# Up projection of an encoder block in groups of 512 columns, two units up and two units down in turn

### Which function is being tuned?

```python
u = _rmsnorm(h, mlp_norm_w[layer])
a = jnp.square(jax.nn.relu(jnp.einsum('bsd,df->bsf', u, w_up[layer])))
h = h + jnp.einsum('bsf,fd->bsd', a, w_down[layer])
```

### What was edited?

The up projection is done in groups of 512 columns. A panel holds 512 columns of half of the 8 k tiles, and two up units add into one bank. The activation tile has 512 columns, is filled after the second unit of a group, squared by ACT instead of DVE, and transposed by four transposes. The units go up, up, down, down. The calls that take the hidden tile into `aT` move from the up units to one unit after that at which its transposes are queued.

```diff
...
 UNITS += [("k", i) for i in range(2, 8)]
 UNITS += [("v", i) for i in range(5)] + [("o", 0), ("v", 5), ("v", 6), ("v", 7), ("mT", 1), ("v", 8), ("v", 9)]
 UNITS += [("wo", j) for j in range(4)] + [("up", 0), ("up", 1)]
-for _j in range(2, FFB):
-    UNITS += [("up", _j), ("dn", _j - 2)]
+for _j in range(2, FFB, 2):
+    UNITS += [("up", _j), ("up", _j + 1), ("dn", _j - 2), ("dn", _j - 1)]
 UNITS += [("dn", FFB - 2), ("dn", FFB - 1)]
 UNIT = {u: n for n, u in enumerate(UNITS)}
 PANEL_OF = {"g4": "wM", "oM": "wM", "g2": "w2", "g1": "w1", "om": "wm"}
...
     return PANEL_AT.get(panel_name(UNITS[u]))
+def opens(u):
+
+    return UNIT[("up", UNITS[u][1] - 1)] if UNITS[u][0] == "up" and UNITS[u][1] % 2 else u
+
+
+def closes(u):
+    return UNIT[("up", UNITS[u][1] + 1)] if UNITS[u][0] == "up" and UNITS[u][1] % 2 == 0 else u
+
+
+HIDDEN_AFTER = {UNIT[("up", 2 * m + 1)] + 1: m for m in range(FFB // 2)}
 LAST_UNIT = {panel_of(u): u for u in range(len(UNITS)) if panel_of(u) is not None}
 FIRST_UNIT = {panel_of(u): u for u in reversed(range(len(UNITS))) if panel_of(u) is not None}
...
-BANKED = [u for u in range(len(UNITS)) if UNITS[u][0] != "dn"]
+BANKED = [u for u in range(len(UNITS)) if UNITS[u][0] != "dn" and opens(u) == u]
 FIRST_TURNED = UNIT[("hv", 2)]
...
     return (0, 1, 2, 4) if UNIT[("q", 1)] <= u < UNIT[("k", 0)] else range(3)
-BANK, BEFORE_IN_BANK = allot(BANKED, {u: u for u in BANKED}, banks_of)
+BANK, BEFORE_IN_BANK = allot(BANKED, {u: closes(u) for u in BANKED}, banks_of)
 def last_in_bank(b, before):
...
     move(hi, ("up", 0), ("wo", 0))
     move(hi, ("up", 1), ("wo", 0))
     move(hi, ("up", 2), ("wo", 1))
-    for panel, before in ((("dn", 0), ("up", 1)), (("up", 3), ("up", 1)), (("dn", 1), ("up", 2))):
+    for panel, before in ((("up", 3), ("up", 0)), (("dn", 0), ("up", 1)), (("dn", 1), ("up", 2))):
         move(hi, panel, before)
-    for panel, before in ((("wo", 2), ("v", 9)), (("wo", 3), ("v", 9)), (("up", 2), ("up", 0)), (("dn", 0), ("up", 1)),
-                          (("up", 3), ("up", 2)), (("dn", 1), ("dn", 0))):
+    for panel, before in ((("wo", 2), ("v", 9)), (("wo", 3), ("v", 9)), (("up", 2), ("up", 0)), (("up", 3), ("up", 1)),
+                          (("dn", 0), ("up", 2)), (("dn", 1), ("up", 3))):
         move(lo, panel, before)
     amid = {}
     for panel, within in ((("up", 0), ("wo", 0)), (("up", 1), ("wo", 3))):
...
         h_tok = over("h_tok", [P, D], w)
         uT = over("uT", [P, 2, KT, P], w, F32R)
         w = [pT_at, pT_end]
-        a_tok = over("a_tok", [P, 2, PC], w)
-        aT = over("aT", [P, 2, 2, PC], w, F32R)
+        a_tok = over("a_tok", [P, 512], w)
+        aT = over("aT", [P, 2, 2, 512], w, F32R)
         h_scratch = over("h_scratch", [P, PC], w)
         slot_at += [xg_at, xg_at + 4 * PANEL, xh_at, xh_at + 4 * PANEL, w[0], far_at]
         assert far_at + 4 * PANEL <= pT_at and w[0] + 4 * PANEL <= pT_end and 8 * PANEL <= 4 * KT * KEYS
...
         bank += [wide[:, 0, :], wide[:, 1, :]]
         def unit_bank(u):
-            return bank[BANK[u]]
+            return bank[BANK[opens(u)]]
         def mix_bank(i):
             return unit_bank(UNIT[("mT", 1)]) if i else bank[4]
...
                 act.activation(mixT[:, 0, 4 * i:4 * i + 4, :], mix_bank(i)[:, :].rearrange("p (k t) -> p k t", t=P),
                                ACT.Copy).then_inc(mixT_hi, 1)
-            def take_hidden(j):
-                act.wait_ge(aT_done, j + 1)
-                if j >= 2:
-                    act.wait_ge(*panel_freed(PANEL_AT[("dn", j - 2)]))
-                act.activation(aT[:, j % 2, 0, :], bank[6 + j % 2][:, 0:256], ACT.Copy).then_inc(aT_hi, 1)
+            def take_hidden(m):
+                act.wait_ge(aT_done, m + 1)
+                if m >= 2:
+                    act.wait_ge(*panel_freed(PANEL_AT[("dn", 2 * m - 3)]))
+                act.activation(aT[:, m % 2, 0, :], bank[6 + m % 2][:, :], ACT.Copy).then_inc(aT_hi, 1)
             act.dma_start(cst[:, C_NW:C_END], consts[:, C_NW:C_END]).then_inc(small_load, 16)
             act.preload_act_table_set("natural_log_exp_and_others")
...
                         act.wait_ge(h_sum_done, 1)
                         inverse_root(h_rs[:, 0:1], h_ssq[:, 0:1], h_rs_done, scale=1.0 / D)
                         act.wait_ge(h_rs_done, 1)
-                elif kind == "up":
+                if u - 1 in HIDDEN_AFTER:
+                    take_hidden(HIDDEN_AFTER[u - 1])
+                if kind == "up" and i % 2:
                     act.wait_ge(proj_done, u + 1)
-                    if i >= 2:
-                        act.wait_ge(aT_done, i - 1)
-                    act.activation(a_tok[:, i % 2, :], unit_bank(u)[:, 0:256], ACT.Relu, scale=h_rs[:, 0:1]).then_inc(act_freed, 1)
-                    if i >= 1:
-                        take_hidden(i - 1)
-                elif (kind, i) == ("dn", FFB - 3):
-                    take_hidden(FFB - 1)
+                    if i > 1:
+                        act.wait_ge(aT_done, i // 2)
+                    act.activation(a_tok[:, :], unit_bank(u)[:, :], ACT.Relu, scale=h_rs[:, 0:1]).then_inc(act_freed, 1)
+                    act.wait_ge(*freed(opens(u)))
+                    act.activation(a_tok[:, :], a_tok[:, :], ACT.Square).then_inc(a_sq_done, 1)
                 if u in MEAN_AFTER:
                     qk_root(MEAN_AFTER[u])
                 if u == SIGMOID_AFTER:
...
                     dve.scalar_tensor_tensor(uT[:, 1, k, :], bank[6 + i % 2][:, P * (k % 2):P * (k % 2) + P], mlp_w(k),
                                              uT[:, 0, k, :].bitcast(F32), ALU.mult, ALU.subtract).then_inc(uT_lo, 1)
-            def take_hidden(j):
-                dve.wait_ge(aT_hi, j + 1)
-                dve.tensor_tensor(aT[:, j % 2, 1, :], bank[6 + j % 2][:, 0:256], aT[:, j % 2, 0, :].bitcast(F32),
+            def take_hidden(m):
+                dve.wait_ge(aT_hi, m + 1)
+                dve.tensor_tensor(aT[:, m % 2, 1, :], bank[6 + m % 2][:, :], aT[:, m % 2, 0, :].bitcast(F32),
                                   ALU.subtract).then_inc(aT_lo, 1)
             dve.memset(warm[:, :], 0.0).then_inc(warm_ready, 1)
...
                         dve.tensor_reduce(h_ssq[:, 0:1], h_ssq[:, :], AX.X, ALU.add).then_inc(h_sum_done, 1)
                     for m in LO_AMID.get(u, ()):
                         split_lo(dve, m, w_lo_dve)
-                elif kind == "up":
-                    dve.wait_ge(*freed(u))
-                    a = a_tok[:, i % 2, :]
-                    dve.tensor_tensor(a, a, a, ALU.mult).then_inc(a_sq_done, 1)
-                    if i >= 1:
-                        take_hidden(i - 1)
-                elif (kind, i) == ("dn", FFB - 3):
-                    take_hidden(FFB - 1)
+                if u - 1 in HIDDEN_AFTER:
+                    take_hidden(HIDDEN_AFTER[u - 1])
                 if u in MEAN_AFTER:
                     qk_result(MEAN_AFTER[u])
                 if u == SIGMOID_AFTER:
...
                         output_share(u, 1)
                     ins = output_share(u, 0)
                 elif kind == "up":
-                    for k in range(KT):
-                        if (i, k) == (0, 4):
+                    for j in range(KT // 2):
+                        k = KT // 2 * (i % 2) + j
+                        if (i, j) == (0, 2):
                             turn_residual(3)
                         pe.wait_ge(uT_lo, k + 1)
-                        ins = product(b[:, 0:PC], [uT[:, x, k, :] for x in range(2)], panel(n, k, 0, PC), k == 0, k == KT - 1)
+                        ins = product(b[:, :], [uT[:, x, k, :] for x in range(2)], panel(n, 2 * j, 0, 512), k == 0, k == KT - 1)
                 else:
-                    pe.wait_ge(aT_lo, i + 1)
+                    pe.wait_ge(aT_lo, i // 2 + 1)
                     if i == 0:
                         pe.wait_ge(pT_act, NA_HEADS)
                     for half in range(2):
                         for f in range(2):
                             c = 1024 * f + 512 * half
                             w = [w_hi[HI_SLOT[n]][:, c:c + 512], w_lo[SLOT[n]][:, c:c + 512]]
-                            ins = product(bank[4 + half][:, :], [aT[:, i % 2, x, P * f:P * f + P] for x in range(2)], w,
+                            ins = product(bank[4 + half][:, :], [aT[:, i // 2 % 2, x, PC * (i % 2) + P * f:PC * (i % 2) + P * f + P] for x in range(2)], w,
                                           (i, f) == (0, 0), (i, f) == (FFB - 1, 1))
                         if (i, half) == (FFB - 1, 0):
                             ins.then_inc(half_done, 1)
...
                     ins = pe.transpose(bank[6 + j % 2][:, P * x:P * x + P], h_tok[:, 256 * j + P * x:256 * j + P * x + P], ident)
                 ins.then_inc(uT_done, 1)
-            def turn_hidden(j):
-                pe.wait_ge(a_sq_done, j + 1)
-                if j >= 2:
-                    pe.wait_ge(aT_lo, j - 1)
+            def turn_hidden(m):
```

(18 more changed lines are left out.)

### What did one profiled run look like?

One profiled execution on the slowest core, in us unless ns is written; L12 is line 12 of the kernel. 1 busy time (PEld: TensorE's weight loads), 2 busy tenths in 40 slices (PEclk: granted clock), 3 DMA queues, 4 the chain that ended last, 5 costly groups with the idle time before them and its releaser, 6 DMA issues. The chain is left out here.

```text
span 381.4 us, 6082 instructions; the slowest of 8 cores (373.5 to 381.4 us)
## 1 busy us (share of the span) xinstructions
PE 348.8 (91%) x2420; PEld 324.2 (85%) x2420; DVE 266.8 (70%) x330; ACT 228.3 (60%) x356; POOL 47.7 (13%) x32
## 2 busy tenths in 40 slices
PE   5868959979999995988999899999979999999996
PEld 1657859979999994988888799999979989989985
DVE  1789995962965044998999537414468999988971
ACT  2779229389864647946623545332577886776640
POOL 0479800000000029700000000000000000000000
PEclk9699989989999999899999999999798999999999
DMA  6998033213533099822401525405999999999801
GB/s 111 330 321 280 1 111 112 67 45 112 205 127 112 0 249 337 289 100 76 146 2 31 169 67 145 164 0 169 308 333 348 353 338 346 346 341 346 298 5 55
DMA packets 16379, 69.54 MB, mean 182 GB/s; under 512 B 1504, under 2 KB 6368, under 8 KB 9312
## 3 DMA queue, kind: packets, MB, share of 16 engines
q1 hardware_dynamic: 15344, 67.37, 53.1%
q10 hardware_dynamic: 1008, 1.80, 1.8%
HBM read 68.64 MB, written 0.52 MB: 181 GB/s over the span
## 5 line engine op out<-in xcount | busy, mean ns | idle before, releaser
L529 DVE TENSOR_TENSOR w_lo<-w_raw,w_hi 128x2048 fp32r<-128x2048 f32 x55 | 125.7, 2312 | 30.3 <-ACT w_hi L648 30.3
L648 ACT ACTIVATE w_hi<-w_raw 128x2048 fp32r<-128x2048 f32 x55 | 103.5, 1913 | 8.1 <-DMA w_raw<-panels 5.1
L1216 PE MATMUL bank<-w_hi,xg_hi 128*128 128x256 f32 x128 | 37.4, 292 | 2.2 <-DVE w_lo L529 2.2
L1216 PE MATMUL bank<-w_hi,uT 128*128 128x256 f32 x128 | 37.0, 289 | 2.2 <-DVE w_lo L529 1.7
L1217 PE MATMUL bank<-w_lo,xg_hi 128*128 128x256 f32 x128 | 37.0, 289 | 0.0
L1218 PE MATMUL bank<-w_hi,xg_lo 128*128 128x256 f32 x128 | 36.9, 288 | 0.0
L1218 PE MATMUL bank<-w_hi,uT 128*128 128x256 f32 x128 | 36.5, 285 | 0.0
L1217 PE MATMUL bank<-w_lo,uT 128*128 128x256 f32 x128 | 36.4, 284 | 0.0
L1216 PE MATMUL bank<-w_hi,xo_hi 128*128 128x256 f32 x96 | 28.7, 299 | 7.5 <-DVE w_lo L529 4.5
L1216 PE MATMUL bank<-xg_hi,w_hi 128*128 128x512 f32 (+1 forms) x64 | 23.5, 368 | 8.9 <-DVE xg_lo L936 4.7
L1217 PE MATMUL bank<-w_lo,xo_hi 128*128 128x256 f32 x96 | 27.9, 290 | 0.0
(11 more groups left out here) (207 smaller groups left out, 897.0 us busy)
## 6 DMA issues: line engine op xcount, KB each, us to landing
w_raw<-panels SPq DMA_DIRECT2D x55, 1024.0 KB, 12.6
xw_raw<-x_win SPq DMA_DIRECT2D x2, 1152.0 KB, 10.4
xg_raw<-x_oth SPq DMA_DIRECT2D x4, 512.0 KB, 10.2
bias<-na_bias ACTq DMA_DIRECT2D x6, 288.0 KB, 2.9
xg_raw<-x_oth SPq DMA_DIRECT2D x1, 1024.0 KB, 16.7
w_raw<-panels SPq DMA_DIRECT2D x3, 256.0 KB, 9.5
bias<-na_bias SPq DMA_DIRECT2D x2, 288.0 KB, 10.0
xg_raw<-x_oth SPq DMA_DIRECT2D x2, 256.0 KB, 8.2
```

The lines of the kernel that those rows point to most:

```text
L529: dve.tensor_tensor(w_lo[SLOT[n]][:, :], w_raw[SLOT[n]][:, :], w_hi[HI_SLOT[n]][:, :].bitcast(F32), ALU.subtract).then_inc(done, 1)
L648: act.activation(w_hi[HI_SLOT[n]][:, :], w_raw[SLOT[n]][:, :], ACT.Copy).then_inc(w_hi_done, 1)
L1216: pe.matmul(dst, a[0], b[0], start=first, stop=False)
```

### How long did it take before?

| | |
|---|---|
| median of three runs | 384.83 us |
| the profiled execution | 383.52 us |
| its span on the slowest core | 381.4 us |
| TensorE matmul (PE) busy | 348.8 us, 91% |
| VectorE (DVE) busy | 266.8 us, 70% |
| ScalarE (ACT) busy | 228.3 us, 60% |
| granted TensorE clock, median of the two dies | 0.966 and 0.963 |

### What was predicted before the run?

The prediction took TensorE to bound the MLP stage. A new 2.8 us idle at the first down unit, less 1.1 us gained by wider matmuls, made +1.7 us, so 386.5 us, with a range of 384.6 to 388.3.

### Faster or slower?

Change in run time: +0.82%.

With the change the kernel takes 387.93 us (median of four executions, 387.21 to 389.0) against 384.52 us before (four, 384.11 to 384.93): slower by 3.4 us between the medians, and by 3.2 us by the ratio of 1.0082, whose 95% interval is 1.0061 to 1.0104. The profiled execution took 387.97 us, its span on the slowest core is 386.1 us. PE is busy for 354.1 us, DVE for 261.2, ACT for 230.7.

A forecast was written before the change was run, and what follows sets the result against it.

The forecast's parts named there:

- six splits of 2.24 us and five copies of 1.85: First down unit: VectorE and ScalarE work ahead of the first hidden tile, making TensorE idle a new 2.8 us.
- That it doesn't repeat: Later unit pairs: about 11.5 us for some 9.7 us of work on either helper, so the idle doesn't recur.
- Sum: +2.8 - 1.1: MLP stage: 2.8 us new idle at the first down unit less 1.1 us from wider matmuls, +1.7 us.
- the gain of 1.1 us: Up units: 0.7 us from shorter matmuls over fifteen units, perhaps 0.4 from fewer switches between transposes and matmuls.
- The further 0.4 us: TensorE in the MLP: fewer switches between transposes and matmuls may give another 0.4 us.
- The way to the other side: First down unit: tile ready in time, no idle, only shorter matmuls count, 383.7 us; faster by over 0.2%: chance 0.11.

### Why was the prediction right or wrong?

In the MLP, TensorE works through units of twelve 512-column matmuls (24 of 256 columns in an up unit before): up units make the hidden tiles, and down units use them. For each unit ScalarE (ACT) copies a weight panel of 1 MB and VectorE (DVE) splits off its low part, and the same two engines take the transposed hidden tile, in the order of their lists.

The direction was right and the time, 387.93 us, lies in the range, but the forecast of 386.5 us, 1.7 us over before, holds half of the loss: 3.4 us were measured. One term was missing and one was too large.

What held. The main cause of the loss is a pause of TensorE at the first down unit, because ACT and DVE serve the panels of later units ahead of the first hidden tile. The prediction counted 2.8 us for it, from six splits of 2.24 us and five copies of 1.85 ahead of the tile. The profile after shows six splits in one row, 13.29 us, on a core whose granted clock had stood at 1.00 in this stage until then, and a wait of 2.5 us on the slowest core and of 2.5 to 2.7 on the others; the down unit starts 2.7 to 2.8 us later than right behind the up unit. With the tile put ahead of the panels in both lists, the pause was gone and the MLP stage of a core (from its first up matmul to the end of its last down matmul, 96.7 us before the change) fell from 100.5 to 96.2 us. With the order changed in DVE's list alone, 2.2 us of it stayed.

That it doesn't repeat held too: from the first transposes on, four units take 11.61 us (304.29 to 315.90), without a wait.

What failed: "Sum: +2.8 - 1.1". The sum took a pause to cost only its own length. Behind the pause the granted clock was 0.50 (1.2 in place of 2.4 GHz) for 3.4 us, on all eight cores, and the first down unit took 4.1 to 4.4 instead of 2.9 us; where it took 4.1, the half clock reached into the next unit. So 1.5 us more are lost. That it comes from the pause was shown from two sides. A pause of 2.5 us put into the kernel before, by one late instruction of DVE and no other change, brought the half clock on all eight cores and made the stage 4.3 us longer. Eleven matmuls thrown away in the pause of the changed kernel took the half clock away on all cores and the down unit back to 2.9 us. What allowed the miss: before, two of the eight cores showed the half clock after the pause of 1.75 us ahead of the second up unit (up 1), but the rows read were of a core without it.

The Trainium skill, page "TensorE: Matmul & The Clock Gate", section "What's actually happening", describes a gate that passes half of the clock's pulses when the engine has been idle and all of them when it is busy, so idling is the throttled state and activity releases it. The trace agrees as far as it goes, with 0.50 behind a pause and 1.00 in a row of work. The same page's section "Wait — 56ns, not 53.3ns?" gives 426.7 ns from start to start for a 512-column matmul at the low clock, and here it is 0.43 us; for the full clock it gives 215.7 ns, where they start 0.23 us apart here, and the measurement decides.

The term that was too large is the gain of 1.1 us: 0.7 from shorter up units and 0.4 from fewer switches between transposes and matmuls. The up unit did fall to 2.80 us (two in 5.61), as predicted; before, it took 2.82 to 2.85, so that is some 0.035 us each and 0.5 over fifteen. The further 0.4 us weren't there: a row of four transposes takes 0.35 us, where two rows of two took 0.27, and that uses up what the first down unit of a pair gains by following an up unit and not transposes (2.79 against 2.87 us). With pause and half clock gone the stage is 0.5 us shorter than before, which is all that the wide groups give.

So the stage, 3.8 us longer than before, splits into 2.8 us of pause and 1.5 of half clock, less 0.5 of gain.

The way to the other side was a tile ready in time, at 383.7 us. It didn't come by itself; with the tile put first in both lists the kernel took 383.56 us in the profiled execution and 382.38 in the shortest, beside 383.48 us in the shortest of the kernel before. Whether it is faster than the kernel before isn't settled, since there is no ratio; the stage says 0.5 us.

### What carries over to other kernels?

When the order of units changes, go through the lists of every helper engine and ask what now stands ahead of the first result that the main engine waits for: work that is ready long before it is needed must not pass the one that is due. And a pause of TensorE can cost more than its length: here 2.5 us of waiting took 1.5 us more in the matmuls that followed. So look at the granted clock of all cores, not of one.

### What was not expected of the hardware?

The half clock comes after pauses as short as these, not every time. After the 1.75 us ahead of the second up unit it came on two of eight cores in the kernel before, and on five of eight in the one with the wait put in. After 2.3 us at the same place it came on three of eight in the changed kernel, and on two to six of eight in the five traces of its variants. After the pause at the first down unit it came on four of eight cores at 1.9 to 2.2 us (the kernel with the order changed in VectorE's list alone), and on sixteen of sixteen at 2.5 to 2.7 us.

It began late in the pause on some cores and in the work behind it on others: in the changed kernel 0.4 to 1.4 us after the first down unit had started, in the kernel with the wait put in 0.2 to 0.3 us before that start on six cores and 0.3 to 0.7 us after it on two. It lasted 3.4 us each time. The eleven thrown-away matmuls cost nothing here: with them the down unit started no later and ran at full clock.
